# Eight frame transposes moved from TensorE to the DMA engines, with seven slots for the normalised tiles and two reordered units

### What is the reference?

```
h = rms_norm(x, norm_g)
u, g_pool, v_a, v_b, g_conv = split(h @ w_in)                 # 1024 -> 2560
pooled = pool_mix(trailing_window_mean(u) - u) * pool_scale    # windows 2, 4, 8, 16
pool_out = silu(g_pool) * pooled
v = v_a * sigmoid(v_b)
c = silu(layer_norm(causal_dwconv(v, 31 taps) + dw_b))
conv_out = silu(g_conv) * (c @ pw_w + pw_b)
y = rms_norm(x + concat(pool_out, conv_out) @ w_out, final_g)
# also returned: the last 15 rows of u and 30 rows of v of each stream
```

### Which lines change?

The tiles 8 to 15 (quads 2 and 3) are no longer transposed by TensorE and copied by ScalarE: SyncE issues a transposing DMA for each, from its HG slot straight to HT, after the projection weights that lie in that part of HT have been cast. Tiles 0 to 7 and 'h' keep the old way. There are seven HG slots instead of four. The third v unit of quad 1 goes ahead of the u units of quad 2, and the fourth to after two u units of quad 3. GpSimd's and VectorE's order is adapted; the roots of tiles up to 13 come ahead of GpSimd's wait for the cconv cache.

```diff
-NHG = 4
+NHG = 7
...
         def sync_program():
...
+            for p in range(8, NPH):
+                sp_ht(p)
             sp_shuffle(0)
...
+        def sp_ht(p):
+            q, pq = p // 4, p % 4
+            sp.wait_ge(cast_d, 11)
+            sp.wait_ge(hg, p)
+            d_ht[p].inc(sp.run(nc.sync.dma_start_transpose, out=HT[:, q, :, pq * 128:(pq + 1) * 128],
+                               in_=HG[hg_slot[p]][:]), 0)
...
+        def wait_ht(e, p):
+            if p == 'h' or p < 8:
+                e.wait_ge(ht, p)
+            else:
+                e.wait_ge(d_ht[p], 0)
...
         def pe_proj(unit, q, m):
...
-                pe.wait_ge(ht, 4 * q + j)
+                wait_ht(pe, 4 * q + j)
...
         def tensor_program():
...
             pe_u_tile(1, 2)
-            pe_trans(8)
             pe_u_tile(1, 3)
             pe_u_release()
             pe_v(1, 0)
-            pe_trans(9)
             pe_v(1, 1)
             pe_trans('h')
-            pe_trans(10)
-            pe_trans(11)
+            pe_v(1, 2)
             pe_proj_h('vbh', MVB, 64)
             pe_proj_h('vah', MVA, 64)
             for c in range(4):
                 pe_u(2, c)
-                pe_trans(12 + c)
             pe_proj_h('uh', MU, 64)
             pe_u(3, 3)
             pe_u(3, 2)
-            pe_v(1, 2)
+            pe_v(1, 3)
             pe_u(3, 1)
             pe_u(3, 0)
-            pe_v(1, 3)
...
         def gpsimd_program():
...
-            for p in range(4, 10):
+            for p in (4, 5, 6, 7, 8, 'h', 9, 10, 11, 12, 13):
                 pool_root(p)
             pool.wait_ge(d_cconv, 0)
...
-            for p in ('h', 10, 11, 12, 13, 14):
-                pool_root(p)
+            pool_root(14)
+            pool_root(15)
             pool_halo(0)
-            pool_root(15)
...
         def vector_program():
...
             dve_v(1, 1)
-            dve_v_h()
             dve_hg(13)
+            dve_v(1, 2)
             dve_hg(14)
+            dve_v_h()
             dve_hg(15)
-            dve_pool_samples()
             dve_counts()
             dve_conv_samples(0)
             dve_conv_samples(1)
+            dve_pool_samples()
             dve_pool_init()
```

More of the change, by code:

```diff
@@ L152, in emit_program @@
         HG = []
-        for k in range(NHG):
+        for k in range(4):
             t, o = at(o, "HG%d" % k, (128, 1024), BF16)
@@ L159, in emit_program @@
         PSB, o = at(o, "PSB", (128, 2, 32), F32)
+        for k in range(4, NHG):
+            t, o = at(o, "HG%d" % k, (128, 1024), BF16)
+            HG.append(t)
         PL, z = at(z_a, "PL", (128, 4, NPH, TAU), BF16)
@@ L257, in emit_program @@
         d_wtab = [sig("d_wtab%d" % s, 16) for s in range(4)]
+        d_ht = {p: sig("d_ht%d" % p, 16) for p in range(8, NPH)}
         d_vw = [sig("d_vw%d" % s, 16) for s in range(2)]
@@ L314, in wk @@
             return WIN[:, m, k * 128:(k + 1) * 128]
-        hg_order = list(range(9)) + ['h'] + list(range(9, 16))
+        hg_order = list(range(9)) + ['h'] + list(range(9, NPH))
         hg_slot = {p: i % NHG for i, p in enumerate(hg_order)}
@@ L610, in act_sq @@
             if p in hg_before:
-                landed(act, ('t', hg_before[p]))
+                if hg_before[p] in d_ht:
+                    act.wait_ge(d_ht[hg_before[p]], 0)
+                else:
+                    landed(act, ('t', hg_before[p]))
             sq.inc(act.run(nc.scalar.activation, out=HG[h][0:n, :], in_=xa(p), func=AF.Square, scale=1.0 / 32.0,
@@ L620, in act_ht @@
             else:
-                if p >= 8:
-                    act.wait_ge(cast_d, 11)
                 q, pq = p // 4, p % 4
@@ L804, in scalar_program @@
             act_ht(7)
-            act_sq(9)
-            act_ht(8)
             act_sq('h')
@@ L809, in scalar_program @@
                 act_u(1, c)
+            act_sq(9)
             act_sq(10)
             act_th(1, 0)
-            act_ht(9)
             act_sq(11)
@@ L816, in scalar_program @@
             act_ht('h')
-            act_ht(10)
-            act_ht(11)
+            act_sq(13)
+            act_th(1, 2)
+            act_sq(14)
             act_v_h()
[L820 to L824, removed]
-            act_sq(15)
[L826 to L830, removed]
+            act_sq(15)
+            for c in range(4):
+                act_u(2, c)
             act_u_h()
@@ L833, in scalar_program @@
             act_u(3, 2)
-            act_th(1, 2)
+            act_th(1, 3)
             act_u(3, 1)
             act_u(3, 0)
-            act_th(1, 3)
             for c in range(4):
@@ L992, in dve_pool_init @@
         def dve_pool_init():
-            for p in (12, 13, 14, 15):
-                landed(dve, ('t', p))
+            for p in range(8, NPH):
+                dve.wait_ge(d_ht[p], 0)
             dve.wait_ge(psamp, 'pls')
@@ L1157, in vector_program @@
             dve_v(0, 3)
-            for p in (6, 7, 8, 9, 'h', 10):
+            for p in (6, 7, 8, 'h', 9, 10):
                 dve_hg(p)
@@ L1163, in vector_program @@
             dve_v(1, 1)
+            dve_hg(13)
+            dve_v(1, 2)
+            dve_hg(14)
             dve_v_h()
-            dve_hg(13)
-            dve_hg(14)
             dve_hg(15)
-            dve_pool_samples()
             dve_counts()
@@ L1174, in vector_program @@
             next(steps)
+            dve_v(1, 3)
             next(steps)
-            dve_v(1, 2)
             next(steps)
-            dve_v(1, 3)
             next(steps)
```

### What does the profiler show before the change?

The page is one execution under the profiler, slowest core; times in us unless marked ns, Lnnn a source line. Parts: engine busy times, 40 slices in busy tenths (PEclk is TensorE's granted clock), DMA queues, the critical chain, the costliest instruction groups (busy, mean ns, idle before and its releaser), DMA issues.

```text
span 277.9 us, 4607 instructions; the slowest of 8 cores (274.9 to 277.9 us)
## 1 busy us (share of the span) xinstructions
PE 256.3 (92%) x1768; PEld 140.5 (51%) x1768; DVE 177.1 (64%) x288; ACT 153.7 (55%) x271; POOL 57.4 (21%) x106
## 2 busy tenths in 40 slices
PE   4389998879999999999999799999999999999991
PEld 1178457547644454444666454545544544454440
DVE  1551255166399999999976564357573765657883
ACT  1455278767822468753299826825706542354374
POOL 0325633284400010006000002102201210121231
PEclk9999999997999999999999999999999999999997
DMA  5999999500399873539995019031426543445235
GB/s 105 332 302 326 338 303 341 180 0 4 91 135 193 194 126 114 77 114 195 132 144 114 0 38 343 21 132 75 151 78 226 170 143 143 164 157 212 92 151 226
DMA packets 23096, 44.37 MB, mean 160 GB/s; under 512 B 9665, under 2 KB 13377, under 8 KB 22946
## 3 DMA queue, kind: packets, MB, share of 16 engines
q1 hardware_dynamic: 21298, 38.90, 45.1%
q0 software_dynamic: 1488, 4.85, 10.9%
q10 hardware_dynamic: 288, 0.33, 0.3%
HBM read 38.00 MB, written 10.93 MB: 176 GB/s over the span
## 4 chain that ended last, share of the span: by engine, by line
PE 75%; DMA 8%; ACT 5%; DVE 3%; POOL 3%; issue 2%; SPq 2%; ACTq 0%; DVEq 0%
PE PS L50 75%; DMA STG<-w_in 5%; DMA VS<-cconv 3%; POOL STAT L50 3%; SPq L50 2%; DVE XR L50 2%; ACT HT L50 1%; ACT JUNKB L50 1%; ACT LNOT L50 1%; DVE HG L50 1%; ACT HG L50 1%; DVE XH L50 1%; POOL VS L50 0%; ACT WT L50 0%; ACT XF L50 0%
## 5 line engine op out<-in xcount | busy, mean ns | idle before, releaser
L50 PE MATMUL PS<-HT,WIN 128*128 128x512 bf16 (+1 forms) x832 | 148.3, 334 | 3.1 <-ACT HT L50 1.8
L50 PEld LDWEIGHTS PS<-HT,WIN 128*128 128x128 bf16 x832 | 71.8, 100 | 67.4 <-ACT HT L50 2.6
L50 ACT ACTIVATE JUNKB<-XR 128x1024 bf16<-128x1024 f32 (+1 forms) x20 | 17.7, 886 | 46.6 <-DVE XR L50 46.6
L50 POOL TENSOR_SCALAR STAT<-STAT 128x1 f32<-128x1 f32 (+2 forms) x34 | 12.8, 376 | 104.5 <-ACT JUNKB L50 73.3
L50 DVE TENSOR_TENSOR XR<-PS,XR 128x512 f32<-128x512 f32 x32 | 22.0, 688 | 19.2 <-PE PS L50 19.1
L50 ACT ACTIVATE WT<-WTAB,PP 128x384 bf16<-128x384 f32 x64 | 33.8, 604 | 0.0
L50 PE MATMUL PS<-WOUT,PL 128*128 128x512 bf16 x128 | 32.9, 379 | 0.0
L50 PE MATMUL PS<-WOUT,MIXC 128*128 128x512 bf16 x128 | 32.8, 379 | 0.0
L50 DVE SCALAR_TENSOR_TENSOR HG<-XA,STAT,GB 128x1024 bf16<-128x1024 f32 x16 | 20.5, 1284 | 15.2 <-POOL STAT L50 15.0
L50 ACT ACTIVATE HT<-PS 128x1024 bf16<-128x1024 bf16 x16 | 16.4, 1023 | 11.3 <-PE PS L50 11.3
L50 ACT ACTIVATE HG<-XA 128x1024 bf16<-128x1024 f32 x16 | 16.9, 1054 | 10.3 <-DMA XA<-xp 8.6
(11 more groups left out here) (104 smaller groups left out, 266.5 us busy)
## 6 DMA issues: line engine op xcount, KB each, us to landing
XA<-xp SPq DMA_DIRECT2D x16, 512.0 KB, 15.8
XR<-xp SPq DMA_DIRECT2D x16, 512.0 KB, 3.4
STG<-w_in SPq DMA_DIRECT2D x12, 512.0 KB, 17.0
yp<-XR SPq DMA_DIRECT2D x12, 512.0 KB, 2.7
vdram<-VST SPq DMA_DIRECT2D x4, 520.0 KB, 4.1
VS<-vdram SPq DMA_DIRECT2D x4, 520.0 KB, 5.5
WIN<-w_in POOLq DMA_DIRECT2D x2, 1024.0 KB, 20.5
WOUT<-w_out POOLq DMA_DIRECT2D x1, 2048.0 KB, 20.0
```

Source lines behind the costliest of these rows:

```text
L50: ins = fn(*args, **kw)
```

### How fast was the old version?

| | |
|---|---|
| time, median of 3 runs | 277.8 us (277.72 to 278.41) |
| profiled execution | 278.99 us, span 277.9 us on its slowest core |
| TensorE busy | 256.3 us, 92% of the span |
| VectorE busy | 177.1 us, 64% |
| ScalarE busy | 153.7 us, 55% |
| GpSimd busy | 57.4 us, 21% |
| TensorE's share of the chain that ended last | 75% |
| `MATMUL PS<-IDB,HG`, the transposes | 136 in 11.1 us, and 7.0 us idle before them |
| `ACTIVATE HT<-PS`, the copies of their banks | 16 in 16.4 us |

### Did it help?

Run time went up by 3.9%.

The changed kernel took 289.09 us (median of 4 runs, 288.46 to 289.21) against 278.11 us before on the same chip: a ratio of 1.0388, 95% interval 1.0368 to 1.0408. It is 11 us slower, where 5 us faster was forecast. The span of the profiled run is 288.0 us (277.9 before). All ratios compare executions in the chip's usual, faster state; one execution, of the kernel with the loads ten microseconds earlier, was in the slower one (325.4 us, with a granted clock of 0.82 to 0.83 on one die) and is left out.

What follows compares the result with a forecast made beforehand. TensorE was taken to bound the kernel, without a gap from about 76 us. Terms of 3.6, 1.44 and 0.90 us, together 5.9 us, less 0.9 us for DMA latency, gave a gain of 5.0 us: 272.8 us, range 269.5 to 277.5.

Steps and rivals of the forecast that it cites:

- The wait of 5.1 us for the cache load: GpSimd stands 5.09 us for the cconv load, roots queued behind it, making a normalised tile late; roots now come first.
- TensorE's gain before 71 us: Three things leave TensorE's line ahead of 76 us, together 5.9 us.
- eight transposes at 0.45 us: On TensorE ahead of 76 us: eight transposes go, each holding the line for 0.45 us, giving 3.6 us.
- a wait of 1.44 us for a normalised tile: On TensorE ahead of 76 us: this wait of 1.44 us goes, as GpSimd's roots come before the cconv load.
- one of 0.90 us for ScalarE's copies: On TensorE ahead of 76 us: this wait of 0.90 us should mostly go, as fewer transposes use up banks.
- The latency of the transposing DMA: From normalised tile to u unit: landing 4.1 to 5.5 us after issue, like plain transfers without other heavy load.
- 0.9 us of waiting in all: Taken off TensorE's gain for the DMA's latency: 0.9 us, as the first u unit of quad 2 waits little.
- The strongest way to the other side: Serial transposing DMAs, 6 to 8 us each, delay quads 2 and 3: about 284 us; slower by over 0.3%: chance 0.18.
- From the start of quad 3 to the end: From about 76 us TensorE's gain should reach the end, if VectorE, nearly full from 80 to 130 us, starts equally earlier.

### Why was the prediction wrong?

**The main cause.** The kernel became 11 us slower because the last of the eight transposing DMAs, that of tile 15, took 19.2 us to land instead of the 3.0 to 6.5 us of the other seven, and TensorE stood 15.4 us for it. It was issued at 67.2 us, between GpSimd's two loads of gate projection weights (66.7 and 67.5 us), and landed when they had, at 86.4 us: from 70 to 86 us the packets of GpSimd's queue took 87.8% of the time of the 16 DMA engines, those of SyncE's 19.7%. With these two loads held back until that DMA had landed, the kernel took 275.1 us, a ratio of 0.990 to the kernel before, and the wait was gone; with only the second of them held the wait was 7.6 us and the time 281.0 us.

**Where the collision came from.** Before, GpSimd issued the weight loads at 73.5 us, right behind the root of the last tile, and that root stood 2.92 us for ScalarE's square of the tile, which in ScalarE's order came behind a copy of quad 2's u units:

```profile
70.69 1.05 ACT L50 ACTIVATE HG<-XA 128x1024 bf16<-128x1024 f32 x1
71.92 0.22 POOL L50 TENSOR_SCALAR STAT<-STAT 128x1 f32<-128x1 f32 x1 [2.92 <-ACT HG L50]
73.55 1.54 POOL L50 DMA_DIRECT2D WIN<-w_in  x2
```

The change reorders ScalarE as well, which the shortened diff does not show: the square of the last tile goes ahead of these copies, and the eight copies of transposed banks are gone. The last square then starts at 62.55 us:

```profile
62.55 1.05 ACT L50 ACTIVATE HG<-XA 128x1024 bf16<-128x1024 f32 x1
```

The last root ends at 65.81 us, and the loads that follow it in GpSimd's program move up by 6.8 us, to 66.7 us. The wait of 5.1 us for the cache load, which the prediction named, had delayed the earlier roots, but it was not what the last root waited for. How much of the 6.8 us each of the two reorderings gives was not tried. The earlier loads alone do no harm: in the kernel before they were put at 63.6 us, and the ratio was 0.998 (0.996 to 1.0002), since TensorE transposed the tiles itself and nothing that it waited for came by DMA at that time. It takes both: the early loads, and a transfer on TensorE's path beside them.

**TensorE's gain before 71 us: right, and larger than the sum.** The prediction took 5.9 us from three terms: eight transposes at 0.45 us (3.6 us), a wait of 1.44 us for a normalised tile, and one of 0.90 us for ScalarE's copies. All three went. In the kernel with the loads held, TensorE began the u units of quad 3 at 71.15 us. It had 80 matmuls there, 17.44 us. Before, it began them at 76.11 us, and the stretch had 96 matmuls, 20.89 us, since a v unit still lay in it that the change puts ahead of quad 2. The lead is 76.11 + 20.89 - 71.15 - 17.44 = 8.4 us. Left out of the sum were three smaller waits, 0.41, 0.33 and 0.23 us, and a stretch of 64 small matmuls for the halo tile that took 3.40 us before, with a granted clock down to 0.50 after the waits, and 2.03 us now: 3.6 + 3.3 us of waits + 1.4 us of clock = 8.3 us. Rows of the kernel before show two of these waits, the 64 matmuls and the clock (0.50, the third number from the end):

```profile
48.65 0.62 PE L50 MATMUL PS<-IDB,HG 128*128 128x128 bf16 x8 [0.41 <-DVE HG L50]
...
60.15 0.62 PE L50 MATMUL PS<-IDB,HG 128*128 128x128 bf16 x8 [0.33 <-DVE HG L50]
...
62.66 3.40 PE L50 MATMUL PS<-HTH,WIN 128*128 128x64 bf16 x64
...
64.00:66.00 2.00, 2.00 (x40) 2.00 (x38) 0.88 (x3) 1.60 (x4) 0.10 (x1) 0.50 0.00 0
```

The fit is not exact, since TensorE came to the stretch with these steps 0.5 us later than before (46.8 us against 46.3).

**The latency of the transposing DMA: the step that failed.** The prediction took 4.1 to 5.5 us from plain transfers "when no other load is heavy", and granted 0.9 us of waiting in all. For seven of eight tiles that was enough: they landed after 3.1 us at the median, 6.5 us at most, and the u units of quad 2 did not wait. For the eighth the condition did not hold: 19.2 us, and TensorE waited 15.4 us where 0.9 us stood in the sum, and lost another 3.2 us at the lower clock behind it, for which the sum had no term. The chance of a slow transfer went to transposing DMAs that hold each other up, not to other loads. The prediction saw that GpSimd's roots would come earlier and did not follow GpSimd's program a few lines further, to the loads behind them. The trace before showed the price: while these loads ran, the read of the rearranged v from DRAM (vdram), issued at 73.0 us, landed only after 15.7 us, and a table of the convolution's taps (wtab) after 17.6 us. The median of four that the prediction read, 5.5 us, hid the slow one. The DMA issues of the kernel before from 70 to 95 us (KB of each, median us to landing) have it:

```profile
WIN<-w_in POOLq DMA_DIRECT2D x2, 1024.0 KB, 20.5
WTAB<-wtab SPq DMA_DIRECT2D x3, 192.0 KB, 17.5
VS<-vdram SPq DMA_DIRECT2D x1, 520.0 KB, 15.7
```

**The strongest way to the other side: the time close, by luck, the mechanism wrong.** The prediction's rival, about 284 us, feared transposing DMAs that run one after another at 6 to 8 us each and hold quad 2. Seven landed after 3.1 us at the median, quad 2 was on time, and one single DMA of quad 3 did the damage.

**From the start of quad 3 to the end: the gain carries, less what is lost on the way.** The books close: 277.9 us before, less a lead of 8.6 us at 71.0 us, where the wait begins, plus the wait of 15.4 us, plus 20.67 - 17.44 = 3.2 us for 80 matmuls that ran partly at half clock behind it, is 287.9 us; the span is 288.0 us. With the loads held, 277.9 - 8.4 + 1.95 of a wait for ScalarE + 1.7 us of lower clock behind it is 273.2 us; the span is 273.3 us. The wait for ScalarE is the same collision moved on: a tap table landed 19.9 us after its issue beside the held loads, and ScalarE, which stood 10.65 us for it, was late with the gate of a v unit. That last link is read from the trace and was not tried by a run of its own.

### What carries over to other kernels?

When work moves from an engine to a DMA, look up which other transfers will be in flight at the moment when it must land, and at which time after the change: whatever makes an engine earlier also makes the transfers earlier that it issues further down its program. Read the slowest landing of a group, not its median, when a transfer is to go on the path. A bulk load that nobody needs for twenty microseconds can be made to wait for the small transfer that someone needs now (here that took the kernel from 289.1 to 275.1 us), and then its next neighbours are to be looked up again.

### What did the runs show of the hardware that was not expected?

A transposing DMA of one tile of 256 KB from SBUF to SBUF landed 3.1 us after its issue at the median of the first seven, and with one tile every 2.05 us the engines were busy 0.64 of the time from 56 to 62 us, an estimate of 0.64 x 2.05 = 1.3 us of all 16 engines a tile. The Trainium skill, "Advanced Engine Details and Errata", section "X-Bar Transpose (TRN2)", says that transposing DMAs on this chip are as fast as regular ones; the 3.1 us here beside 3.9 us for the first vdram write of the kernel before, a plain transfer of 520 KB, do not speak against it, but no run here moves the same bytes both ways. Beside some 2 MB of weight loads the same DMA took 19.2 us, and a plain vdram write issued 2.4 us later on the same queue took 18.1 us. In the kernel before, which issues no transposing DMA, the plain vdram read issued 0.5 us ahead of the same loads took 15.7 us: the slowdown is not one of transposing.
